# Norms of a two-layer mixture-of-experts trunk: GpSimd's order of work, the spread of the inverse root, and the lag of the low halves

## The edit

- In the second norm (n = 1), GpSimd issues all the modulation loads up to the end of the output projection before the first sum of squares, where it issued one behind every sum. For this, the seven pieces that are used in the projection get seven slots in place of four (two in the room of the second scan's gates, one in that of its partial products), and the loads into the new slots wait for the end of the scan. The two pieces after them are loaded behind the sums.
- The inverse root isn't laid on the diagonal of a matrix by DVE and multiplied with a matrix of ones any more. PE takes its column, repeated 128 times by a step of zero, as the stationary operand, and the identity as the moving one, in a matmul for each 128 tokens. So in all five norms and in the norm of the heads.
- DVE makes the low half of a tile one tile behind the scaling, not two.
- Some semaphores of the scan are shared between layers and directions, with counts that run on, as three more semaphores are needed for the loads.

```diff
@@ ada_ring
         elif ADA_WO <= n < ADA_MOD2:
-            s = (4, 5, 0, 1)[(n - ADA_WO) % 4]
+            s = (4, 5, 0, 1, 6, 7, 8)[n - ADA_WO]
@@ ada_buf
-            return ar((a_sg, a_pv)[s // 2 - 1] + s % 2 * D, D)
+            return ar((a_sg, a_pv, a_f1, a_t2)[s // 2 - 1] + s % 2 * D, D)
@@ DVE: stats(n, c0)
                 dve.wait_ge(rstd_ready, n + 1)
-                link(nc.vector.reciprocal(stat[:, ch], stat[:, ch]))
-                tt(ndiag[:, ch], ident.unsqueeze(1).broadcast_to((128, NCH - c0 // 128, 128)), bc(stat[:, ch], 128),
-                   ALU.mult).then_inc(diag_ready, 1)
+                nc.vector.reciprocal(stat[:, ch], stat[:, ch]).then_inc(diag_ready, 1)
@@ DVE: modulated(n, l, w)
-                for kt in range(KT + 2):
+                for kt in range(KT + 1):
                     if kt < KT:
                         mod_scaled(n, l, w, kt, B[6])
-                    if kt >= 2:
-                        mod_lo(n, l, w, kt - 2)
+                    if kt >= 1:
+                        mod_lo(n, l, w, kt - 1)
@@ DVE: norm of the heads
                 dve.wait_ge(orstd, l + 1)
-                link(nc.vector.reciprocal(sv[:, :, ch], sv[:, :, ch]))
-                for hh in range(HEADS):
-                    tt(odiag[:, hh, ch], ident.unsqueeze(1).broadcast_to((128, NCH - c0 // 128, 128)), bc(sv[:, hh, ch], 128),
-                       ALU.mult).then_inc(odg, 1)
+                nc.vector.reciprocal(sv[:, :, ch], sv[:, :, ch]).then_inc(odg, 1)
@@ GpSimd: ada_loads
+                    if n == ADA_WO + 4:
+                        pool.wait_ge(o_ev[0][1], NCH)
@@ GpSimd: the norms
                 if n == 1:
-                    ada_loads(ADA_FIRST, ADA_WO + 5)
+                    ada_loads(ADA_FIRST, ADA_MOD2)
                 if n == 2:
-                    ada_loads(ADA_MOD2 + 2, ADA_N)
+                    ada_loads(ADA_MOD2, ADA_N)
...
                 for kt in range(1, KT):
                     if kt < KT - 1:
                         sums(n, c0, kt)
-                    if n == 1:
-                        ada_loads(min(ADA_WO + 4 + kt, ADA_MOD2 + 2), min(ADA_WO + 5 + kt, ADA_MOD2 + 2))
@@ PE: spread(n, c0)
                 pe.wait_ge(diag_ready, n + 1)
-                mm(B[6][:, c0:], ones[:], ndiag[:, c0 // 128:NCH].rearrange("p c n -> p (c n)"),
-                   start=True, stop=True).then_inc(bcast_mm, 1)
+                for c in range(c0 // 128, NCH):
+                    ins = mm(B[6][:, c * 128:(c + 1) * 128], stat[:, c:c + 1].broadcast_to((128, 128)), ident,
+                             start=True, stop=True)
+                ins.then_inc(bcast_mm, 1)
@@ PE: norm of the heads
                 for hh in range(HEADS):
-                    pe.wait_ge(odg, HEADS * l + hh + 1)
-                    mm(B[2 + hh][:, c0:], ones[:], odiag[:, hh, c0 // 128:].rearrange("p c n -> p (c n)"),
-                       start=True, stop=True).then_inc(obc, 1)
+                    pe.wait_ge(odg, l + 1)
+                    for c in outs_ch[l]:
+                        ins = mm(B[2 + hh][:, c * 128:(c + 1) * 128],
+                                 stat[:, NCH * hh + c:NCH * hh + c + 1].broadcast_to((128, 128)), ident, start=True, stop=True)
+                    ins.then_inc(obc, 1)
```

More of the change, by code:

```diff
@@ L203, in bass_hybrid_trunk @@
         diff = ar(a_q, 2048).rearrange("p (g n) -> p g n", g=4)
-        odiag = ar(a_qp, 2048).rearrange("p (h c n) -> p h c n", h=HEADS, n=128)
         sq_o = ar(a_ks, 2048).rearrange("p (h n) -> p h n", h=HEADS)
@@ L209, in bass_hybrid_trunk @@
         u32 = ar(a_pv, 2048).rearrange("p (b n) -> p b n", b=4)
-        ndiag = ar(a_s + 512, 512).rearrange("p (c n) -> p c n", n=128)
         sq_sum = ar(a_s + 1024, 512)
@@ L296, in bass_hybrid_trunk @@
         ada_t_in = [sem(f"ada_t_in{i}") for i in range(ADA_FIRST // 2)]
-        ada_in = [sem(f"ada_in{i}") for i in range(6)]
+        ada_in = [sem(f"ada_in{i}") for i in range(9)]
         shift_mm, shift_ready = sem("shift_mm"), sem("shift_ready")
@@ L322, in bass_hybrid_trunk @@
         lvl_ev = [[sem(f"lvl_ev{l}{d}") for d in range(2)] for l in range(DEPTH)]
[L323 to L326, removed]
+        kst_tr = sem("kst_tr")
+        kst_ev = sem("kst_ev")
+        st_mm = sem("st_mm")
+        st_ev = sem("st_ev")
         o_mm = [[sem(f"o_mm{l}{d}") for d in range(2)] for l in range(DEPTH)]
@@ L668, in keys_tm @@
                         c = order[d][g]
-                        act.wait_ge(kst_tr[l][d], g + 1)
-                        nc.scalar.activation(ks[:, c * 512:(c + 1) * 512], SB[g][:], ACT.Copy).then_inc(kst_ev[l][d], 1)
+                        act.wait_ge(kst_tr, 3 * (2 * l + d) + g + 1)
+                        nc.scalar.activation(ks[:, c * 512:(c + 1) * 512], SB[g][:], ACT.Copy).then_inc(kst_ev, 1)
                 def pool_out(g):
@@ L1042, in states @@
                     for g in range(3):
-                        dve.wait_ge(st_mm[l][d], g + 1)
+                        dve.wait_ge(st_mm, 3 * (2 * l + d) + g + 1)
                         bk = SB[(3, 0, 1)[g]]
@@ L1052, in states @@
                                                                      bk[:, hh * 128:(hh + 1) * 128], ALU.mult, ALU.add)
-                        ins.then_inc(st_ev[l][d], 1)
-                        dve.wait_ge(st_ev[l][d], g + 1)
+                        ins.then_inc(st_ev, 1)
+                        dve.wait_ge(st_ev, 3 * (2 * l + d) + g + 1)
                 def pool_out(g):
@@ L1522, in scan @@
                             ins = nc.tensor.transpose(SB[g][:, hh * 128:(hh + 1) * 128], ks[:, ti * 128:(ti + 1) * 128], ident)
-                        ins.then_inc(kst_tr[l][d], 1)
+                        ins.then_inc(kst_tr, 1)
                     fill("keys")
@@ L1526, in scan @@
                         c = order[d][g]
-                        pe.wait_ge(kst_ev[l][d], g + 1)
+                        pe.wait_ge(kst_ev, 3 * (2 * l + d) + g + 1)
                         for hh in range(HEADS):
@@ L1531, in scan @@
                                      v_t[:, c, hh * 128:(hh + 1) * 128], start=True, stop=True)
-                        ins.then_inc(st_mm[l][d], 1)
+                        ins.then_inc(st_mm, 1)
                     fill("states")
-                    pe.wait_ge(st_ev[l][d], 3)
+                    pe.wait_ge(st_ev, 3 * (2 * l + d) + 3)
                     for c in outs_ch[l]:
```

## The program it belongs to

```python
def rms_norm(x, w):
    xf = x.astype(jnp.float32)
    y = xf * lax.rsqrt(jnp.mean(xf * xf, axis=-1, keepdims=True) + EPS)
    return (y * w.astype(jnp.float32)).astype(x.dtype)

def modulate(h, shift, scale):
    return h * (1 + scale) + shift

def hgrn_readout(o, g, w):
    B, L = o.shape[:2]
    o = o * lax.rsqrt(jnp.mean(o * o, axis=-1, keepdims=True) + EPS) * w.reshape(HGRN_HEADS, HGRN_HEAD_DIM)
    return o.reshape(B, L, D_HGRN) * jax.nn.silu(g)

# in each layer l (mod_l, mod_c: silu(c) @ w_ada[l] + b_ada[l], six parts for latents and context)
u_lat = modulate(rms_norm(h_lat, norm_w[l, 0]), mod_l[:, 0], mod_l[:, 1])
...
h_lat = h_lat + (mod_l[:, 2] * y_lat).astype(h_lat.dtype)
...
v = modulate(rms_norm(h_lat, norm_w[l, 1]), mod_l[:, 3], mod_l[:, 4])
```

## Baseline

| what | value |
|---|---|
| time, median of 3 runs | 1936.35 us (1934.51 to 1939.75) |
| the profiled execution's own time | 1932.62 us |
| its span in the profile | 1930.8 us |
| PE busy | 1834.2 us (95%) |
| DVE busy | 1560.4 us (81%) |
| ACT busy | 1059.8 us (55%) |
| POOL busy | 96.3 us (5%) |
| mean granted PE clock | 0.978 of full speed |
| share of the chain of waits that is PE | 87% |
| share of the chain that is DVE | 8% |

### Profiler output for the unedited kernel

The page is one execution under the profiler, slowest core; times in us unless marked ns, Lnnn a source line. Parts: engine busy times, 40 slices in busy tenths (PEclk is TensorE's granted clock), DMA queues, the critical chain, the costliest instruction groups (busy, mean ns, idle before and its releaser), DMA issues.

```text
span 1930.8 us, 25612 instructions
## 1 busy us (share of the span) xinstructions
PE 1834.2 (95%) x8932; PEld 1540.2 (80%) x8932; DVE 1560.4 (81%) x1884; ACT 1059.8 (55%) x1237; POOL 96.3 (5%) x133
## 2 busy tenths in 40 slices
PE   5899988899999999998899999999999999999996
PEld 4688877788887877898788888888888888888875
DVE  7986778777767736666599999999999999999997
ACT  4312132322223224224588888788888888888875
POOL 0000002000100010001000000000000000000010
PEclk9999999899999999999799999999999999999998
DMA  7421233355554413125499999999999999999993
GB/s 310 173 99 66 93 142 118 111 196 181 205 201 165 164 66 131 66 72 203 171 379 374 384 376 368 384 374 378 378 369 386 373 378 378 374 387 369 389 393 141
DMA packets 76384, 495.55 MB, mean 257 GB/s; under 512 B 8608, under 2 KB 8864, under 8 KB 22688
## 3 DMA queue, kind: packets, MB, share of 16 engines
q1 hardware_dynamic: 61488, 439.65, 59.2%
q0 software_dynamic: 14832, 55.06, 7.7%
HBM read 486.80 MB, written 7.86 MB: 256 GB/s over the span
## 4 chain that ended last, share of the span: by engine, by line
PE 87%; DVE 8%; issue 2%; DMA 1%; ACT 1%; POOL 1%; DVEq 0%; SPq 0%; ACTq 0%; POOLq 0%
PE bank L1370 20%; PE bank L1372 20%; PE bank L1371 20%; PE bank L1785 5%; PE bank L1782 5%; PE bank L1783 5%; PE bank L1512 4%; DVE w_lo L813 1%; DVE spill L895 1%; PE bank L1742 1%; DVE arena L822 1%; DVE arena L895 1%; DVE raw L895 1%; PE bank L1378 1%; PE bank L1540 1%
## 5 line engine op out<-in xcount | busy, mean ns | idle before, releaser
L822 DVE TENSOR_TENSOR w_lo<-raw,w_hi 128x1024 fp32r<-128x1024 f32 x452 | 546.0, 1231 | 52.1 <-ACT w_hi L543 34.2
L543 ACT ACTIVATE w_hi<-raw 128x1024 fp32r<-128x1024 f32 x452 | 472.1, 1061 | 94.4 <-PE bank L1372 82.0
L1370 PE MATMUL bank<-w_hi,u_hi 128*128 128x512 f32 x1008 | 400.4, 397 | 3.7 <-DVE w_lo L822 1.7
L1372 PE MATMUL bank<-w_hi,u_lo 128*128 128x512 f32 x1008 | 393.2, 390 | 0.0
L1371 PE MATMUL bank<-w_lo,u_hi 128*128 128x512 f32 x1008 | 392.5, 389 | 0.0
L1370 PE MATMUL bank<-u_hi,w_hi 128*128 128x512 f32 (+1 forms) x912 | 349.2, 383 | 28.2 <-DVE w_lo L813 15.5
L1371 PE MATMUL bank<-u_lo,w_hi 128*128 128x512 f32 (+1 forms) x912 | 344.9, 378 | 0.0
L1372 PE MATMUL bank<-u_hi,w_lo 128*128 128x512 f32 (+1 forms) x912 | 344.6, 378 | 0.0
L822 DVE TENSOR_TENSOR w_lo<-arena,w_hi 128x1024 fp32r<-128x1024 f32 x224 | 272.5, 1223 | 15.2 <-ACT w_hi L543 3.5
L543 ACT ACTIVATE w_hi<-arena 128x1024 fp32r<-128x1024 f32 x224 | 237.9, 1062 | 58.1 <-PE bank L1785 54.5
L530 ACT ACTIVATE w_hi<-raw 128x1024 fp32r<-128x1024 f32 x130 | 136.2, 1056 | 197.5 <-PE bank L1372 178.8
(11 more groups left out here) (183 smaller groups left out, 1681.9 us busy)
## 6 DMA issues: line engine op xcount, KB each, us to landing
raw<-in_ms SPq DMA_DIRECT2D x226, 1024.0 KB, 7.3
arena<-in_ms SPq DMA_DIRECT2D x112, 1024.0 KB, 7.3
raw<-in_ws SPq DMA_DIRECT2D x68, 1024.0 KB, 4.8
raw<-in_ada_t POOLq DMA_DIRECT2D x72, 512.0 KB, 3.8
arena<-in_ada_t SPq DMA_DIRECT2D x6, 1024.0 KB, 20.7
arena<-in_ada_t POOLq DMA_DIRECT2D x8, 512.0 KB, 6.9
h<-in_xt SPq DMA_DIRECT2D x2, 1024.0 KB, 8.9
y_rows<-arena POOLq DMA_DIRECT2D x4, 512.0 KB, 8.1
```

The source lines that it names most:

```text
L543: nc.scalar.activation(w_hi[:, (S0["moe"] + s) % NS, :], half_of(m_slot(n % NRM), s % 2, 0), ACT.Copy).then_inc(hi_done, 1)
L822: return nc.vector.tensor_tensor(out, a, b, op)
L1370: mm(out, lh, rh, start=start, stop=False)
L1372: return mm(out, ll, rh, start=False, stop=stop)
```

## Measured

Run time went down by 0.51%.

| | before | after |
|---|---|---|
| time, median | 1938.05 us (1934.51 to 1940.35, 4 runs) | 1926.56 us (1926.0 to 1928.7, 4 runs) |
| ratio after to before | | 0.9949 (0.9935 to 0.9962) |
| the profiled execution's own time | 1932.62 us | 1926.51 us |
| its span | 1930.8 us | 1924.7 us |
| PE busy | 1834.2 us | 1836.2 us |

The kernel is faster by half a per cent, about 10 us. So stretches are compared in the traces, and whole times by the repeated runs.

What follows compares the result with a forecast made beforehand. PE was taken to set the time, idling on short steps of other engines where the change acts. 5 + 1.6 + 1 + 5.3 + 1 = 13.9 us, less 1 us for reappearing handoffs, gave 1923.5 us, range 1917.5 to 1930.5.

Steps and rivals of the forecast that it cites:

- 5 us for the wait: Second norm: without loads between GpSimd's sums, the last square ends earlier and 5 us of PE's wait is saved.
- 1.6 for column sums at full clock: Second norm: PE keeps its clock after a shorter idle, so column sums take 1.92 us, not 3.57; 1.6 us saved.
- 1 for the rest: Second norm: the spread and the first feed-forward products, which ran slowly too, gain about 1 us together.
- the last square ends at about 334.4: Second norm: step behind the 5 us, with the last tile of h ready at 333.54 and no loads between sums.
- The spread: 0.75 us at each of seven places, 5.3 us: Five norms and each layer's norm of the heads: dropping DVE's diagonal (0.69 us) and a handoff saves about 0.75 us each.
- what is cut from PE's idle time counts in full: Where the change acts, PE idles waiting for short steps on other engines, so every cut there shortens the kernel fully.
- the weight stream has room in these stretches: Where the change acts, weight loading was said to have slack and so not to limit the gain; no separate size.
- the matmuls of the spread themselves cost nothing: All norms: the spreading matmuls stream as many columns as before, so nothing was counted for them.
- The lag: 0.5 us at two norms: Low half one tile behind: PE's idle of 3.42 us before the first product falls some 0.5 us; 1 us in all.
- The rival, a burst of loads that starves PE: Output projection: seven modulation loads delay its weights, PE starves at lower clock, ending about 1943 us; chance of slower 0.03.

Runs made afterwards that it cites:

- the short adds: Kernel after the change, with GpSimd's adds of tiles 2 to 6 in the second norm cut to 8 of 512 columns: 1924.49 us, ratio to before 0.9935.

## Looking back

### Why the prediction was right, and where it was not

The change was forecast to bring 12.9 us against 1936.35 us, at 1923.5; it came to 1926.56 and, in a second set, 1927.15, about 10 us less than before (ratios 0.9949 and 0.9950). The range held the time. The largest part that is located, and the main cause, is the order of GpSimd's loads and sums in the second norm: it shortens PE's gap between the output projection and the feed-forward by 4.0 us, whether alone (17.26 to 13.30) or beside the other parts (16.03 to 11.98), and the runs give it 3.5 and 4.4 us. The new spread and the shorter lag without the order gave 6.0 us in the runs (ratio 0.9969, 0.9957 to 0.9981), of which the traces locate 2.9. For the whole change they locate about 7 of the 10 us.

The table has the places where the change acts, in us, from one trace of each kernel:

| stretch | before | new spread alone | new spread and lag | whole change |
|---|---|---|---|---|
| first norm, column sums to first product | 15.80 | 15.08 | 15.08 | 15.07 |
| first layer, head sums to last product of the output projection | 55.59 | 55.31 | 55.28 | 55.30 |
| second norm, last product before to first product behind | 17.26 | 16.59 | 16.03 | 11.98 |
| the next 96 products | 24.22 | 24.61 | 24.53 | 23.28 |
| third norm, column sums to first product | 7.95 | 7.71 | 7.21 | 7.21 |
| second layer, head sums to first product | 7.86 | 7.62 | 7.61 | 7.61 |
| fourth norm, last product before to first product behind | 6.21 | 7.35 | 7.03 | 7.70 |
| fifth norm, column sums to spread | 2.88 | 2.42 | 2.42 | 2.42 |

Without the row of the 96 products the sums are 1.5, 2.9 and 6.3 us less than before; with it, 1.1, 2.6 and 7.2. So the time fell well inside the range although both large terms, the second norm and the spread, were too large: its width of 13 us helped, and the 3 us that nothing here locates brought the time nearer to the forecast than the located terms would have.

**The second norm: 5 us for the wait, 1.6 for column sums at full clock, 1 for the rest.** The mechanism was right: GpSimd had sat 15.85 us on a load's wait, with its sums behind it. The order brought 4.0 us of the gap in place of 5 + 1.6. The step that failed is "the last square ends at about 334.4": it ended at 337.92 (337.29 + 0.63). It was read off the old times of DVE, and in the old trace DVE was on time only because the sums were held up. There the first reduction on DVE took 1.27 us behind the last three of its seven output tiles, where GpSimd was waiting, and 2.32 us behind three earlier ones, where it was adding. These rows of the timeline of before show both:

```profile
315.79 1.52 POOL L1277 TENSOR_TENSOR arena<-arena 128x512 f32<-128x512 f32 x1 [0.42 <-ACT arena L553]
...
316.09 2.31 DVE L895 CUSTOM_DVE_ANT_0 spill<-raw,vec 128x1024 bf16<-128x1024 f32 x1
...
321.46 1.27 DVE L895 CUSTOM_DVE_ANT_0 spill<-arena,raw,vec 128x1024 bf16<-128x1024 f32 x1
```

With every add on time, all six beside an add take 2.3, the last update of h begins 3.7 us later than it had (336.39, was 332.67; PE's last product is 0.75 later), and PE waits for it. With the adds cut to 8 columns the reductions went back to 1.27 us and the gap fell from 11.98 to 8.67 us: 3.3 us of the gain were given back this way. For the same reason the column sums did not all keep the full clock, as PE was idle for 2.69 us in their middle: they took 1.05 and 1.77 us, 2.8 in place of the 3.57 of before and the 1.92 forecast.

Behind the sixth tile of the kernel after, GpSimd's add runs from 327.34 to 328.82 us, and DVE's reduction starts in the middle of it, at 327.59, and ends at 329.90, 1.08 us after the add, nearly as if it had begun its work when the add was over. The Trainium skill, in "SBUF — State Buffer", section "Who interferes with whom", states that a DVE instruction with two SBUF inputs contends with a GpSimd instruction that reads SBUF, that the lock on the port pair they share is exclusive, and that issue order decides who blocks. By that rule, the trace agrees within 0.2 us: a reduction that stood still until 328.82 and then took its 1.27 us would end at 330.09.

**The first products of the feed-forward and the spread at the lower clock.** With a shorter gap both were said to lose less, 1 us together. In the windows of the two traces (stretch; its length; busy us and count of PE, PEld, DVE, ACT, POOL; granted clock; DMA share; GB/s) this is seen, first before:

```profile
346.00:350.00 4.00, 0.58 (x2) 0.14 (x1) 3.49 (x9) 2.50 (x6) 0.00 (x0) 0.50 0.00 0
350.00:354.00 4.00, 4.00 (x10) 3.13 (x11) 4.00 (x12) 2.10 (x5) 0.00 (x0) 0.50 0.01 4
354.00:358.00 4.00, 4.00 (x17) 3.27 (x16) 4.00 (x12) 2.65 (x7) 0.00 (x0) 0.88 0.00 0
```

and after:

```profile
342.00:346.00 4.00, 1.09 (x5) 0.73 (x4) 3.32 (x9) 1.70 (x4) 0.00 (x0) 0.50 0.15 61
346.00:350.00 4.00, 4.00 (x14) 3.22 (x13) 4.00 (x11) 2.63 (x6) 0.00 (x0) 0.71 0.00 0
350.00:354.00 4.00, 4.00 (x19) 3.29 (x19) 4.00 (x11) 2.00 (x6) 0.00 (x0) 1.00 0.00 0
```

The lower level is 0.50 of 2.4 GHz, 1.2 GHz. It lasts 4.8 us into the products before (349.89 to about 354.7) and 2.7 after (345.36 to about 348.1), worth half of the 2.1 us, about 1 us. For the products the term held in the whole change: the first 96 took 23.28 us (23.57 in its second trace) in place of 24.22. It is not the shorter gap alone that does it, though: with only the order of the loads changed, the gap was 3.96 us shorter and the lower clock still lasted 5.7 us into the products. The spread itself gained nothing; it took 2.07 us at the lower clock, as before (2.08).

**The spread: 0.75 us at each of seven places, 5.3 us.** This term was too large. Alone the new spread gave 2.3 us (ratio 0.9988, 0.9977 to 0.9999), and the traces locate 1.5 us. Two steps behind it failed. The first is that what is cut from PE's idle time counts in full. It does in the first norm (0.72 us) and in the second, where the column sums and the spread are 0.72 us closer together (338.82 to 343.03 with the spread alone, 339.46 to 344.39 before). Before the first norm of the heads PE's idle falls by 0.73 (1.47 to 0.74), but the projection behind it ends only 0.3 us sooner; why no more is left was not tried. In the third norm only 0.24 us comes through, since DVE had filled a wait for ACT with the diagonal. The second is the size: the fourth and fifth norm and the second norm of the heads spread 256 tokens, not 512, and there the diagonal took 0.43 us (fourth norm) in place of 0.69. The fifth norm gained 0.46 us and the second norm of the heads 0.24.

That the weight stream has room in these stretches did not hold before the fourth norm. In all five traces with the new spread, whatever the order of the modulation loads, one 1 MB load of expert weights that stands on the chain of waits takes 8.7 to 9.1 us, against 7.6 in the three of kernels that keep DVE's diagonals. From the chain of waits (start us, duration us), first before and then after:

```profile
909.52 7.56 DMA raw<-in_ms
```

```profile
902.62 8.94 DMA raw<-in_ms
```

The fourth norm, from the last product before it to the first behind it, takes 0.8 to 1.8 us longer in these five traces than in that of before. Why the load gets slower was not tried and stays open. That the matmuls of the spread themselves cost nothing held: 2.07 us against 2.08 for 512 tokens, both at 1.2 GHz.

**The lag: 0.5 us at two norms.** It held: 0.5 us in the second norm, where PE's idle was 2.91 in place of 3.42, and 0.5 in the third behind the new spread (7.71 to 7.21). With the lag changed alone the time did not move beyond its interval (1936.64 against 1936.84 us).

**The rival, a burst of loads that starves PE.** It did not come. GpSimd issued three loads at once at 277.57, and the norm of the heads, from 278 to 288.9 us, moved 329 GB/s against 192 in the same stretch before; but from PE's first product of the output projection to its last it took 44.44 us (288.94 to 333.38), against 44.75 (287.88 to 332.63).

### What to carry to other kernels

When a wait is taken from an engine, that engine's work moves beside other work, and durations read from the old trace no longer hold for either. Look in the old trace for the same instruction with and without the neighbour at work; here 2.32 and 1.27 us stood a few rows apart in the same loop, and three such steps were the missing 3 us. Work taken off an engine counts only where that engine does not wait for something else right behind it: the diagonal of 0.69 us was worth 0.72 us in one norm and 0.24 in another. A price read at one place holds only for places of the same size: three of the seven had half the tokens.

### What the runs showed of the hardware beside this

A stationary operand that is one column repeated 128 times by a step of zero cost PE no more than a plain one: four float32 matmuls of 128 columns took 2.07 us, one of 512 with a plain operand 2.08, both at the granted clock of 0.50.

The same idle time of PE is not always followed by the same clock. In the first scan, before the new order of loads has had any effect, PE idles 2.35 us; before, the transposes behind it ran in 1.50 us, after in 2.78:

```profile
168.01 1.50 PE L1522 MATMUL bank<-cst,arena 128*128 128x128 f32 x12 [2.35 <-DVE arena L1025]
```

```profile
167.41 2.78 PE L1517 MATMUL bank<-cst,arena 128*128 128x128 f32 x12 [2.35 <-DVE arena L1021]
```

The granted clock from 168 to 172 us was 1.00 and 0.64. It was 1.00 in the other four kernels that lack a part of the change too, and 0.57 both in the second trace of the whole change and with the short adds. Another such step, between 198 and 214 us, came with the order of the loads alone (0.76 and 0.81 in the two halves) and with the short adds (0.78 and 0.79), at 1.00 in the rest, and cost these two about 3 us. Such steps may be part of why runs of one kernel lie some 9 us apart (1933.27 to 1941.99 us in 29 runs of the kernel before). Whether the first of them falls by chance, or is tied to the whole change, eight traces with one execution each cannot tell; of the change only the first norm and the shared semaphores lie ahead of it, and each of these without the other kept 1.00.
